# A permutation of the normed activations moved from VectorE's reads to TensorE's weight loads

## The edit

VectorE now writes hn in plain feature order in all norms, with contiguous reads. The transposes after the second and the fourth norm, and all gathers, take every fourth column of a 512-column half of hn as their weights (a stride of four elements, 16 bytes). The tiles that TensorE computes hold the same values as before.

```diff
+def adjacent_tile(k):
+
+    return slice((k // SK) * SK * P + k % SK, (k // SK + 1) * SK * P, SK)
...
-            def norm(adjacent=False):
-
-
+            def norm():
...
                     for t in range(TT):
-                        normed, plain, gain = hn[:, t, cols], h[:, t, cols], gains[:, cols]
-                        if adjacent:
-                            normed = normed.rearrange("q (k p) -> q k p", k=SK)
-                            plain = plain.rearrange("q (p k) -> q k p", k=SK)
-                            gain = gain.rearrange("q (p k) -> q k p", k=SK)
-                        nc.vector.scalar_tensor_tensor(out=normed, in0=plain, scalar=rstd[:, t:t + 1], in1=gain,
+                        nc.vector.scalar_tensor_tensor(out=hn[:, t, cols], in0=h[:, t, cols],
+                                                       scalar=rstd[:, t:t + 1], in1=gains[:, cols],
                                                        op0=ALU.mult, op1=ALU.mult).then_inc(s_hn, 1)
...
-            norm(adjacent=True)
+            norm()
...
-            def transpose_x():
+            def transpose_x(cols):
...
                             ins = nc.tensor.transpose(bank[k // 2][:, (k % 2) * T + t * P:(k % 2) * T + (t + 1) * P],
-                                                      hn[:, t, plain_tile(k)], ident[:, :])
+                                                      hn[:, t, cols(k)], ident[:, :])
...
             pe.wait_ge(s_h, 4)
-            transpose_x()
+            transpose_x(adjacent_tile)
...
             pe.wait_ge(s_h, 12)
-            transpose_x()
+            transpose_x(adjacent_tile)
...
-                            ins = matmul(bank[6 + b][:, kk * P:(kk + 1) * P], hn[:, t, plain_tile(k)], pick[:, t],
+                            ins = matmul(bank[6 + b][:, kk * P:(kk + 1) * P], hn[:, t, adjacent_tile(k)], pick[:, t],
                                          start=t == 0, stop=t == TT - 1)
```

More of the change, by code:

```diff
@@ L1240, in _ @@
             pe.wait_ge(s_const, 2)
-            transpose_x()
+            transpose_x(plain_tile)
             tiles = ((slice(0, P), slice(0, P)), (slice(P, T), slice(0, P)), (slice(P, T), slice(P, T)))
```

## The program it belongs to

```python
for i in range(DEPTH):                      # DEPTH = 2
    hn = rmsnorm(h, mix_norm[i])
    h = h + (dilated_mixer if i == 0 else stick_breaking_mixer)(hn, ...)
    hn = rmsnorm(h, ffn_norm[i])
    if i == 0:
        h = h + swiglu(hn, ffn_w_gate_up[j], ffn_w_down[j])       # 1024 -> 2 x 3584 -> 1024
    else:
        h = h + moe_swiglu(hn, w_router, w_gate_up, w_down)       # top 2 of 8 experts
return rmsnorm(h, final_norm)
```

## Baseline

| | |
|---|---|
| time, median of 3 (range) | 1790.46 us (1789.59 to 1790.88) |
| profiled execution: time / span | 1790.88 / 1788.8 us |
| mean granted TensorE clock | 0.99 of full |
| PE busy (TensorE matmul) | 1731.9 us, 97% |
| PEld busy (weight load) | 1487.7 us, 83% |
| DVE busy (VectorE) | 1271.3 us, 71% |
| ACT busy (ScalarE) | 1070.1 us, 60% |
| HBM traffic | 257 GB/s over the span |

### Its profile

The page is one execution under the profiler, slowest core; times in us unless marked ns, Lnnn a source line. Parts: engine busy times, 40 slices in busy tenths (PEclk is TensorE's granted clock), DMA queues, the critical chain, the costliest instruction groups (busy, mean ns, idle before and its releaser), DMA issues.

```text
span 1788.8 us, 25803 instructions
## 1 busy us (share of the span) xinstructions
PE 1731.9 (97%) x9766; PEld 1487.7 (83%) x9766; DVE 1271.3 (71%) x1096; ACT 1070.1 (60%) x1037; POOL 48.1 (3%) x87
## 2 busy tenths in 40 slices
PE   7999999899999899789999999999999999999997
PEld 7999998699998888578888888888888888888885
DVE  5444454554444544579899899898998998998997
ACT  4444443444443455457677777677777776776775
POOL 1000000001100011100000000000000000000000
PEclk9999999999999999999999999999999999999999
DMA  9533432255555433269999999999999999999992
GB/s 333 184 119 120 136 122 95 71 180 186 189 187 190 142 130 118 72 199 354 342 348 362 349 348 370 341 348 378 332 348 364 348 356 354 348 364 347 348 373 106
DMA packets 384398, 460.73 MB, mean 258 GB/s; under 512 B 7105, under 2 KB 314305, under 8 KB 384337
## 3 DMA queue, kind: packets, MB, share of 16 engines
q1 hardware_dynamic: 383584, 457.21, 77.1%
q0 software_dynamic: 752, 2.65, 0.4%
HBM read 458.78 MB, written 1.05 MB: 257 GB/s over the span
## 4 chain that ended last, share of the span: by engine, by line
PE 95%; DVE 3%; ACT 1%; issue 1%; DMA 1%; DVEq 0%; SPq 0%; ACTq 0%
PE bank L1132 92%; PE bank L1501 1%; PE bank L1268 1%; ACT w_hi L473 1%; DMA raw<-in_dil_w_in 1%; DVE hn L788 0%; PE bank L1233 0%; DVE w_lo L744 0%; ACT hn L480 0%; DVE newton L765 0%; DVE a_s L852 0%; DVE nmax L857 0%; ACT a_s L531 0%; DVE x_lo L796 0%; ACT a_pT L541 0%
## 5 line engine op out<-in xcount | busy, mean ns | idle before, releaser
L744 DVE TENSOR_TENSOR w_lo<-raw,w_hi 128x2048 fp32r<-128x2048 f32 x436 | 998.3, 2292 | 314.1 <-ACT w_hi L473 298.9
L473 ACT ACTIVATE w_hi<-raw 128x2048 fp32r<-128x2048 f32 x436 | 835.4, 1916 | 212.1 <-PE bank L1132 207.9
L1132 PE MATMUL bank<-w_hi,g_hi 128*128 128x512 f32 x896 | 356.3, 398 | 1.5 <-DVE g_lo L1025 1.5
L1132 PE MATMUL bank<-w_lo,g_hi 128*128 128x512 f32 x896 | 352.6, 394 | 0.0
L1132 PE MATMUL bank<-w_hi,g_lo 128*128 128x512 f32 x896 | 350.7, 391 | 0.0
L1132 PE MATMUL bank<-x_hi,w_hi 128*128 128x256 f32 x960 | 275.3, 287 | 1.6 <-DVE x_lo L796 1.6
L1132 PE MATMUL bank<-x_hi,w_lo 128*128 128x256 f32 x960 | 272.6, 284 | 0.0
L1132 PE MATMUL bank<-x_lo,w_hi 128*128 128x256 f32 x960 | 272.5, 284 | 0.0
L1132 PEld LDWEIGHTS bank<-w_hi,g_lo 128*128 128x128 f32 x896 | 168.6, 188 | 35.2
L1132 PEld LDWEIGHTS bank<-w_lo,g_hi 128*128 128x128 f32 x896 | 168.3, 188 | 35.4
L1132 PEld LDWEIGHTS bank<-w_hi,g_hi 128*128 128x128 f32 x896 | 168.3, 188 | 35.4 <-issue 1.7
(11 more groups left out here) (180 smaller groups left out, 1692.3 us busy)
## 6 DMA issues: line engine op xcount, KB each, us to landing
raw<-in_moe_w_gate_up SPq DMA_DIRECT2D x224, 1024.0 KB, 7.4
raw<-in_moe_w_down SPq DMA_DIRECT2D x112, 1024.0 KB, 7.3
raw<-in_dil_w_in SPq DMA_DIRECT2D x36, 1024.0 KB, 4.9
raw<-in_ffn_w_gate_up SPq DMA_DIRECT2D x28, 1024.0 KB, 5.3
raw<-in_ffn_w_down SPq DMA_DIRECT2D x14, 1024.0 KB, 5.0
raw<-in_sb_w_qkv SPq DMA_DIRECT2D x12, 1024.0 KB, 5.1
raw<-in_dil_w_out SPq DMA_DIRECT2D x4, 1024.0 KB, 4.9
raw<-in_sb_w_out SPq DMA_DIRECT2D x4, 1024.0 KB, 5.0
```

What stands on the lines that cost most here:

```text
L473: nc.scalar.activation(w_hi[:, b], raw[:, a], ACT.Copy).then_inc(s_hi, c[s_hi].step())
L744: nc.vector.tensor_tensor(w_lo[:, b], raw[:, a], w_hi[:, b].bitcast(F32), ALU.subtract).then_inc(s_split, c[s_split].step())
L1132: return nc.tensor.matmul(*a, **k)
```

## Measured

Slower: a run takes 1.8% more time than it did.

The changed kernel takes 1823.45 us (median), the kernel before 1790.18 us beside it: a ratio of 1.0183, 95% interval 1.0171 to 1.0196, that is 30.6 to 35.1 us slower. The profiled executions span 1822.9 and 1788.8 us, 34.1 us apart. Busy shares barely move: TensorE's matmuls stay at 97%, VectorE's busy time falls by 2.6 us.

A forecast was written before the change was run, and what follows sets the result against it. The prediction took TensorE to bound the kernel, its matmul line holding 92% of the chain. From 1790.5 us it took off 1 for the norms and added 17.5 for nine gathers: 1807 us, range 1789 to 1825 us.

The forecast's parts named there:

- That every nanosecond of a gather reaches the end: Nine gathers on TensorE, eight inside the loop at full clock, all on the path: anything their loads lose adds to the end.
- The price of a strided load: TensorE's weight loads in gathers: VectorE's factor 1.52 for this stride, so a gather grows by 1.9 us, nine by 17.5 us.
- loads taking twice as long: Case for the nine gathers: each load takes twice as long, adding 33.6 us, for a time of about 1823 us.
- The norms: Second and fourth norm: contiguous VectorE reads save at most 3.1 us; strided transposes set the pace, shrinking this to about 1.
- The strongest way to the other side: Gathers: strided columns load as fast as neighbouring ones, 3.73 us stays; about 1787.5 us, within 0.2% (chance of same 0.24).

## Afterwards

### Why the prediction was right in direction and too small in size

**The measured cause.** The change made the kernel slower by 33.3 us (1823.45 against 1790.18) because TensorE's weight loads in the nine gathers read every fourth fp32 column. A pair of load and matmul takes 0.227 us instead of 0.109 at full clock, a gather 3.77 us more, and gathers stand in TensorE's own stream, which had no idle time to take them up. Eight gathers at full clock account for 30.2 us. With the gathers' loads made contiguous and everything else of the change kept, the kernel took 1788.95 us, no slower than the kernel before beside it (1791.24 us); with the strided gathers alone put into the kernel before it took 1825.42 us.

**That every nanosecond of a gather reaches the end: right.** The prediction took the nine gathers as part of the path, so that what their loads lose is added to the end. The turn of the expert loop grew by 3.79 us, the gather in it by 3.77.

**The price of a strided load: the step that failed.** No row of the kernel before had a strided weight load, and the prediction took VectorE's ratio for the same stride, 1.129 / 0.744 = 1.52, as the price. That made 17.5 us for nine gathers, where 30.16 us in eight at full clock and 2.38 us in the first, 32.5 us in all, were measured; the ratio on TensorE was 0.227 / 0.109 = 2.08. The forecast of 1807 us therefore carried half of the loss, though the range of 1789 to 1825 us held the time. The figure that it gave for loads taking twice as long, 1823 us, is what came out, but was not taken for the likeliest. That it fits so closely is partly luck: it has 33.6 us for the gathers, no term for the clock (2.7 us in the profiled execution) and only 1 us of gain where the trace has 1.7 up to the first gather. In this case the ratio did not carry over from one engine to the other. VectorE lost 0.385 us over 512 elements, 0.75 ns an element; TensorE lost 0.118 us over 128 columns, 0.92 ns a column. Taken as an addition per element, VectorE's rows would have given 128 x 0.75 = 0.096 us a load, and 9 x 32 x 0.096 = 27.7 us, much nearer. This was worked out after the result and rests on this one pair of engines; at half clock it would have been wrong, as a strided pair cost 0.02 us more there. That the two engines lose the time to the same mechanism isn't shown.

**The rule behind the stride.** At full clock a gather took 3.73 us with contiguous loads, 3.92 with a stride of 8 bytes, 7.50 with 16 bytes and 7.66 with 32 bytes. So the cost sets in between a stride of 8 and one of 16 bytes; from 16 on, no two neighbouring columns lie within 16 bytes. The Trainium skill, Advanced Engine Details and Errata, section Memory Cachelines, states that SBUF has 16-byte cachelines and that at least two hits on one are needed to absorb the access latency. The four strides measured at full clock agree with that rule, but for the 5% at 8 bytes; at half clock strided transposes took no longer than contiguous ones (3.29 and 3.28 us). A stride of 12 bytes, which would place the edge, was not run, so that cachelines are the cause is argued and not shown.

**The norms: the gain was there, but much of it was lost.** The prediction said that contiguous reads take 1.5 us off each of two norms, and that strided transposes would then set the pace and leave about 1 us of 3.1. VectorE gave its 1.56 us in the second norm and in the fourth, and the transposes ended 0.92 and 0.45 us sooner, counted from the first write of hn. TensorE did set the pace, but not because of the stride: with contiguous transposes the 16 loads took 3.28 us, with strided ones 3.29, both at a granted clock of 0.50. The sum for this term, 1 us, was near the 1.4 us of the trace, for a wrong reason. The row of loads that it was worked out from (four in 0.71 us) had been taken at half clock already. The small gain shows in the kernel with contiguous gathers, 2.3 us faster than before between the medians (0.4 to 3.8 by the interval).

**What was not in the sum.** In the profiled execution of the changed kernel the clock fell to its lower level once more behind the first, slow gather, for about 6.8 us, and the first expert's matmuls took 0.63 us instead of 0.39: 2.7 us. The kernel with a stride of eight elements in its gathers shows no such fall in its profile and took 1823.09 us, while the kernel before with nothing but the strided gathers put in shows a shorter one (1825.42 us), so this is no fixed part of the loss. Of the fifteen executions of the changed kernel on record, the six with a mean granted clock of 0.990 or more took 1820.8 to 1822.3 us, the nine with less 1823.4 to 1825.2 us. TensorE had been idle for 1.5 us ahead of the fall, but it was so in the kernel before too (clock 1.00 there), so what decides it stays open. Against it stand 1.7 us gained up to the first gather, of which 0.8 are owed to the clock too: rows of two short matmuls ahead of it took 0.37 us where they had taken 0.57.

**The strongest way to the other side didn't come true.** It was that a weight load, slow already (the prediction's 0.117 us a pair is a gather's span divided by 32; by starts it is 0.109), fetches a strided column as fast as a neighbouring one. At full clock it doesn't. At half clock it nearly does: pairs in the first gather were 0.233 us apart strided and 0.213 contiguous, and transposes 0.213 in both cases. The Trainium skill, TensorE: Matmul & The Clock Gate, section LDWEIGHTS, states a load time of the number of columns divided by 1.2 in ns, from which an estimate for 128 columns is 107 ns. By that figure the contiguous gather is bound by its loads, and at full clock the trace agrees: 0.109 us a pair, while matmuls with twice the moving columns (256) start hardly further apart, every 0.12 us. At half clock the trace differs from the figure: a contiguous pair takes 0.213 us.

### What to carry to other kernels

A stride of four fp32 elements in an operand has to be paid somewhere. Count who reads the tile and how often before it is moved: VectorE read it once for each of two norms, under 1 us each on the path, TensorE read it in nine gathers on the bounding engine. Where a strided operand must be priced without a row of its own, work it out both ways from the nearest row, by the ratio (17.5 us here) and by the extra time per element (27.7 us; 32.5 were measured), take the two as parts of the range, and look at the clock of the stretch where it will run. Of the steps tried here, one of 8 bytes was nearly free, and one of 16 bytes doubled the time of a gather at full clock.

### What the hardware showed that was not expected

The price of the stride hangs on TensorE's granted clock. At full clock (2.4 GHz) strided pairs of load and matmul in a gather started 0.233 us apart and contiguous ones 0.112. At half clock (1.2 GHz) strided pairs of a gather stayed at 0.233 us, and contiguous ones were at 0.213. So the strided pairs of a gather are bound by something that doesn't follow TensorE's clock. That it is SBUF's side is argued from the steps in the stride, and no run separates it from another fixed rate. It is not a fixed time of every strided load either: sixteen transposes at half clock took 3.29 us strided and 3.28 contiguous, 0.213 us apart in both. Why a gather pays 0.02 us a pair there and a transpose nothing stays open, and no run has strided transposes at full clock.
